# Keeping key products in SBUF across the steps of a bidirectional delta-rule recurrence, and scaling the states on ScalarE

## What was changed

Each latent block's key and query products are made once, for steps 0 and 1, and ScalarE copies them from PSUM into four SBUF tiles KK0 to KK3 of 128 x 1024 fp32 (`products_out`). For steps 2 and 3 TensorE makes no products, and VectorE multiplies the decays with the tiles in SBUF. ScalarE scales each state by its decay into a tile SD ahead of the update (`state_decay`, four 128x128 activations), so that the update on VectorE is a single addition of 128x512. The tiles lie over parts of the residual X and of the weight buffer RAW[0], so the load of the first half of X and one weight load (`refill(g0 + 10)`) are moved behind the last reads of the tiles. TensorE gets waits on the copies where it would write the same PSUM banks.

```diff
     msq=3, mss=1, mrt=2, mrr=1, mrb=2, map_=3, vtr=4, vte=4, ktr=4, kte=4->8, ... kk=9->5, ... sst=8->14
...
+        KK = [place(f"KK{b}", [P, H, 2, P], F32, w) for b, w in enumerate((r_raw, r_x, r_x + 4096, r_raw + 4096))]
+        SD = [place(f"SD{d}", [P, H, P], F32, (r_x + 8192, r_kd)[d]) for d in range(2)]
...
 (SyncE)
                     for s in range(PT_ - 2):
-                        if s % 2 == 0 and s // 2 + 1 < PT_ // 2 - 1:
+                        if s % 2 == 0 and s // 2 + 1 < PT_ // 2 - 2:
                             refill(g0 + s // 2 + 1)
...
-                    sp.dma_start(X[:, 0:4, :, :], t["xs"][:, 0:4] if l else t["xT"][:, 0:4]).then_inc(S["xa"], 16)
                     for i in range(2, NB):
                         sp.wait_ge(S["ke"], o["ke"] + 2 * i - 2)
                         sp.wait_ge(S["qe"], o["qe"] + 2 * i - 2)
                         gates_in(i)
+                    sp.wait_ge(S["cm"], o["cm"] + 8)
+                    sp.wait_ge(S["atm"], o["atm"] + 8)
+                    refill(g0 + 10)
+                    sp.wait_ge(S["sst"], o["sst"] + 11)
+                    sp.dma_start(X[:, 0:4, :, :], t["xs"][:, 0:4] if l else t["xT"][:, 0:4]).then_inc(S["xa"], 16)
...
 (ScalarE)
+                    def products_out(i, d):
+
+                        act.wait_ge(S["kk"], o["kk"] + 2 * i + d + 1)
+                        if i == 0 and d == 1:
+                            act.wait_ge(S["atm"], o["atm"] + 2)
+                        c, e = kk_bank(i, d)
+                        for a in range(2):
+                            last = nc.scalar.copy(KK[blocks[i][d]][:, 2 * a:2 * a + 2, :, :],
+                                                  bank(c + e * a).rearrange("p (h q c) -> p h q c", h=2, q=2))
+                        last.then_inc(S["kte"], 1)
+
+                    def state_decay(s, d):
+
+                        if s:
+                            act.wait_ge(S["sst"], o["sst"] + 4 * s)
+                        else:
+                            act.wait_ge(S["s0_in"], o["s0_in"] + 32)
+                        n = (blocks[s][d] * 2 + d) * H
+                        for h in range(H):
+                            last = nc.scalar.activation(SD[d][:, h, :], SS[d][:, h, :], ACT.Identity,
+                                                        scale=SMALL[:, 5, n + h:n + h + 1])
+                        last.then_inc(S["sst"], 1)
...
                     context_weights()
+                    products_out(0, 0)
                     context_turned()
+                    products_out(0, 1)
                     gate_less(1, 0)
-                    gate_less(1, 1)
                     context_norms_out()
                     corner_out(0)
                     inverse_out(0, 0)
+                    gate_less(1, 1)
                     gate_grown(1, 0)
                     gate_grown(1, 1)
                     inverse_out(0, 1)
+                    state_decay(0, 0)
                     gate_decay(1, 0)
+                    products_out(1, 0)
                     gate_decay(1, 1)
+                    state_decay(0, 1)
+                    products_out(1, 1)
...
                             inverse_out(i, n)
+                        if i < LB - 1:
+                            state_decay(i, 0)
+                            state_decay(i, 1)
...
 (VectorE)
                     def decayed(i, d, parts=(1, 0)):
 
                         v = 2 * i + d
-                        dve.wait_ge(S["kk"], o["kk"] + min(v + 1, 9))
+                        if i == LB or v == 1:
+                            dve.wait_ge(S["kk"], o["kk"] + min(v + 1, 5))
+                        else:
+                            dve.wait_ge(S["kte"], o["kte"] + min(v + 5, 8))
...
-                            if e == 1:
+                            if 1 < i < LB:
+                                last = nc.vector.tensor_tensor(out[d][:, :, :], KK[blocks[i][d]][:, :, q, :], x[d][:, :, :], ALU.mult)
+                            elif e == 1:
...
                     def state(s, d):
 
                         dve.wait_ge(S["su"], o["su"] + 2 * s + d + 1)
-                        for h in range(H):
-                            x = SS[d][:, h, :]
-                            last = nc.vector.scalar_tensor_tensor(out=x, in0=x, scalar=egt[:, blocks[s][d], d, h:h + 1],
-                                                                  in1=hb(4 * d + 1)[:, h, :], op0=ALU.mult, op1=ALU.add)
-                        last.then_inc(S["sst"], 1)
+                        dve.wait_ge(S["sst"], o["sst"] + 4 * s + 2)
+                        nc.vector.tensor_tensor(SS[d][:, :, :], SD[d][:, :, :], hb(4 * d + 1), ALU.add).then_inc(S["sst"], 1)
...
 (TensorE)
-                            pe.wait_ge(S["sst"], o["sst"] + 2 * s - 1 + d)
+                            pe.wait_ge(S["sst"], o["sst"] + 4 * s - 1 + d)
...
                     context_values()
+                    pe.wait_ge(S["kte"], o["kte"] + 5)
                     first_product(0, 0)
+                    pe.wait_ge(S["kte"], o["kte"] + 6)
                     key_state(0, 0)
...
                     for s in range(LB - 1):
                         i = s + 1
...
-                        key_products(i, 0)
+                        if i == 1:
+                            key_products(i, 0)
                         solve(s, 0)
                         solve(s, 1)
-                        key_products(i, 1)
+                        if i == 1:
+                            key_products(i, 1)
                         query_state(s, 0)
                         query_state(s, 1)
+                        if i == 1:
+                            pe.wait_ge(S["kte"], o["kte"] + 8)
                         first_product(i, 0)
```

More of the change, by code:

```diff
@@ L129 @@
     pads=3, p_out=PT_, tap=12, taps=12, conv=12, silu=12, csq=8, css=8, crt=2, crr=2, kdm=4, kde=4, kdw=272, gce=2, gcr=144, mke=1, mex=1, wi=2, leaf=1, wst=320, crb=8, chat=16,
-    msq=3, mss=1, mrt=2, mrr=1, mrb=2, map_=3, vtr=4, vte=4, ktr=4, kte=4,
+    msq=3, mss=1, mrt=2, mrr=1, mrb=2, map_=3, vtr=4, vte=4, ktr=4, kte=8,
     g_tr=1, g_cp=1, gate_e=2, gate_b=4, gate_mm=1, gate_t=3, gate_x=6,
-    ga=96, gb=64, dtm=10, dta=10, eg=8, de=10, dtn=10, ke=8, qe=8, qs=8, kk=9, cm=10, atm=10, u1=20, pm=10, pe_=10,
-    qm=10, um=20, xm=5, xt=10, ks=8, xs=8, ym=10, vn=10, vs=9, om=10, oa=8, su=8, sst=8,
+    ga=96, gb=64, dtm=10, dta=10, eg=8, de=10, dtn=10, ke=8, qe=8, qs=8, kk=5, cm=10, atm=10, u1=20, pm=10, pe_=10,
+    qm=10, um=20, xm=5, xt=10, ks=8, xs=8, ym=10, vn=10, vs=9, om=10, oa=8, su=8, sst=14,
     o_sq=5, o_rt=2, ors=2, o_dn=5, rr=5, rot=5, krc=5, pmm=9, pev=9, qrc=4,
@@ L1431, in _ @@
                             split_hi(g0 + 12)
-                            act.wait_ge(S["kk"], o["kk"] + 9)
+                            act.wait_ge(S["kk"], o["kk"] + 5)
                             attention_hi(0)
@@ L1463, in _ @@
                         nc.scalar.copy(SS[d][:, :, :], bank(4 + d).rearrange("p (h c) -> p h c", h=H)).then_inc(S["sst"], 1)
-                    act.wait_ge(S["sst"], o["sst"] + 2 * LB)
+                    act.wait_ge(S["sst"], o["sst"] + 14)
                     for d in range(2):
@@ L2990, in _ @@
                     own_turn(0)
-                    pe.wait_ge(S["sst"], o["sst"] + 2 * LB)
+                    pe.wait_ge(S["sst"], o["sst"] + 14)
                     own_turn(1)
```

## The computation

```python
def _gdn_chunked(q, k, v, g, beta, s0):
    ...
    decay = jnp.exp(jnp.where(incl, gc[..., :, None] - gc[..., None, :], -jnp.inf))
    kb = kc * bc[..., None]
    lower = jnp.where(strict, jnp.einsum('nbhik,nbhjk->nbhij', kb, kc) * decay, 0.0)
    rhs = jnp.concatenate([vc * bc[..., None], kb * jnp.exp(gc)[..., None]], axis=-1)
    sol = lax.linalg.triangular_solve(eye + lower, rhs, left_side=True, lower=True, unit_diagonal=True)
    u, w = sol[..., :DV], sol[..., DV:]
    intra = jnp.where(incl, jnp.einsum('nbhik,nbhjk->nbhij', qc, kc) * decay, 0.0)

    def step(S, inp):
        q_i, k_i, u_i, w_i, g_i, a_i = inp
        v_new = u_i - jnp.einsum('bhck,bhkv->bhcv', w_i, S)
        o_i = (jnp.einsum('bhck,bhkv->bhcv', q_i * jnp.exp(g_i)[..., None], S)
               + jnp.einsum('bhij,bhjv->bhiv', a_i, v_new))
        g_last = g_i[..., -1:]
        S = (S * jnp.exp(g_last)[..., None]
             + jnp.einsum('bhck,bhcv->bhkv', k_i * jnp.exp(g_last - g_i)[..., None], v_new))
        return S, o_i
    ...

def _deltanet(q, k, v, z, a_f, a_b, b_f, b_b, a_log, dt_bias, norm_g, s0_f, s0_b):
    ...
    o_f, s_f = _gdn_chunked(qn, kn, v, g_f, beta_f, s0_f)
    flip = lambda t: jnp.flip(t, axis=1)
    o_b, s_b = _gdn_chunked(flip(qn), flip(kn), flip(v), flip(g_b), flip(beta_b), s0_b)
    ...
```

## Where the time went without the edit

| quantity | before |
|---|---|
| time, median of 3 runs | 1798.57 us (1796.0 to 1802.94) |
| the profiled execution: own time, span | 1795.4 us, 1793.6 us |
| PE busy | 1730.5 us (96%) |
| DVE busy | 1263.6 us (70%) |
| ACT busy | 846.4 us (47%) |
| POOL busy | 521.8 us (29%) |
| chain that ended last | PE 82%, DVE 8%, DMA 3%, issue 3%, ACT 3% |
| granted TensorE clock, mean | 0.99 |

### One profiled run, no edit

One profiled execution on the slowest core, in us unless ns is written; L12 is line 12 of the kernel. 1 busy time (PEld: TensorE's weight loads), 2 busy tenths in 40 slices (PEclk: granted clock), 3 DMA queues, 4 the chain that ended last, 5 costly groups with the idle time before them and its releaser, 6 DMA issues.

```text
span 1793.6 us, 33484 instructions
## 1 busy us (share of the span) xinstructions
PE 1730.5 (96%) x13554; PEld 1649.8 (92%) x13554; DVE 1263.6 (70%) x2087; ACT 846.4 (47%) x1455; POOL 521.8 (29%) x418
## 2 busy tenths in 40 slices
PE   5999999999999999999999999999999999999997
PEld 2889996789999999999999999778899999999997
DVE  2688776798635776776665557668987777788885
ACT  1555427744342231322325653476446665756663
POOL 5000002174441140421551000215822323333235
PEclk9999999999999999999999999999999999999998
DMA  8653213023557779687527861651133677887662
GB/s 341 255 211 104 79 60 83 2 67 120 202 190 244 290 222 336 234 269 290 182 71 213 187 147 48 141 95 55 38 112 118 218 252 234 306 291 244 225 205 83
DMA packets 128037, 316.66 MB, mean 177 GB/s; under 512 B 37828, under 2 KB 64236, under 8 KB 108172
## 3 DMA queue, kind: packets, MB, share of 16 engines
q1 hardware_dynamic: 121740, 279.49, 44.6%
q0 software_dynamic: 4608, 33.56, 9.6%
q10 hardware_dynamic: 1536, 1.48, 0.2%
HBM read 286.01 MB, written 95.49 MB: 213 GB/s over the span
## 4 chain that ended last, share of the span: by engine, by line
PE 82%; DVE 8%; DMA 3%; issue 3%; ACT 3%; SPq 1%; POOL 0%; POOLq 0%; DVEq 0%; ACTq 0%
PE PS L2389 48%; PE PS L2458 19%; DMA ADA<-ada 1%; PE PS L2660 1%; PE PS L2748 1%; PE PS L2706 1%; PE PS L2685 1%; PE PS L2890 1%; PE PS L2674 1%; DVE MPR L1812 1%; PE PS L2526 1%; PE PS L2694 1%; PE PS L2898 1%; PE PS L2873 1%; PE PS L2860 1%
## 5 line engine op out<-in xcount | busy, mean ns | idle before, releaser
L2389 PE MATMUL PS<-HH,HI 128*128 128x320 f32 (+1 forms) x1280 | 299.9, 316 | 5.2 <-DVE HL L1561 5.2
L2389 PE MATMUL PS<-HL,HI 128*128 128x320 f32 (+1 forms) x1280 | 295.4, 312 | 0.0
L2389 PE MATMUL PS<-HH,LO 128*128 128x320 f32 (+1 forms) x1280 | 293.5, 310 | 0.0
L957 ACT CAST HI<-RAW 128x2048 fp32r<-128x2048 f32 x64 | 121.9, 1904 | 274.0 <-PE PS L2389 246.8
L2389 PEld LDWEIGHTS PS<-HH,HI 128*128 128x128 f32 x1280 | 215.3, 190 | 5.8 <-issue 5.7
L2389 PEld LDWEIGHTS PS<-HL,HI 128*128 128x128 f32 x1280 | 219.3, 191 | 0.0
L2389 PEld LDWEIGHTS PS<-HH,LO 128*128 128x128 f32 x1280 | 217.1, 190 | 0.0
L2458 PE MATMUL PS<-FB,WHL 128*128 128x320 f32 x1344 | 199.4, 309 | 5.3 <-DVE TMP L1689 2.4
L2458 PE MATMUL PS<-HB,WHL 128*128 128x322 f32 (+1 forms) x1344 | 202.5, 313 | 2.1 <-DVE TMP L1689 1.5
L2458 PEld LDWEIGHTS PS<-FB,WHL 128*128 128x128 f32 x1344 | 197.1, 188 | 7.6 <-DVE WHL L1606 5.4
L2458 PEld LDWEIGHTS PS<-HB,WHL 128*128 128x128 f32 x1344 | 201.7, 191 | 2.4 <-issue 2.4
(11 more groups left out here) (380 smaller groups left out, 2874.9 us busy)
## 6 DMA issues: line engine op xcount, KB each, us to landing
RAW<-ws SPq DMA_DIRECT2D x64, 1024.0 KB, 5.1
wp<-ws SPq DMA_DIRECT2D x32, 1024.0 KB, 8.2
RAWB<-wp SPq DMA_DIRECT2D x128, 256.0 KB, 4.0
WM<-adt SPq DMA_DIRECT2D x48, 512.0 KB, 9.2
RAWB<-ws SPq DMA_DIRECT2D x96, 256.0 KB, 3.9
FS<-hb SPq DMA_DIRECT2D x28, 640.0 KB, 8.6
ADA<-ada SPq DMA_DIRECT2D x16, 1024.0 KB, 7.8
wp<-ws POOLq DMA_DIRECT2D x16, 1024.0 KB, 10.1
```

Source lines behind the costliest of these rows:

```text
L957: nc.scalar.copy(HI[g % 2][:, :], RAW[g % 2][:, :]).then_inc(hi_ready, 1)
L2389: last = pe.matmul(bank(2 * u + a)[:, 0:e], w[:, cols], m[:, a * HT:a * HT + e], start=(k == 0 and f), stop=(k == KT - 1 and e_))
```

## Forecast, written ahead of the run

TensorE and VectorE were taken as both nearly full, 15.70 and about 14.7 us in 15.70 us a step. Terms summed to about 1.3 us a layer, 2.6 us in all (0.15%), giving 1796 us, range 1789 to 1802.

## On the chip

The kernel now needs 0.58% more time.

| quantity | before | after |
|---|---|---|
| time, median | 1797.34 us (1795.58 to 1802.94) | 1807.72 us (1806.64 to 1810.40) |
| ratio | 1 | 1.0058, 95% interval 1.0048 to 1.0068 |
| span of the profiled execution | 1793.6 us | 1806.1 us |
| PE busy | 1730.5 us | 1723.8 us |
| DVE busy | 1263.6 us | 1267.4 us |

The change makes the kernel slower by 10 us, or 0.58%.

A forecast was written before the change was run, and what follows sets the result against it.

The forecast's parts named there:

- Four products a step, half of them beside GpSimd, give back about 1 us: VectorE's products for steps 2 and 3, both operands from SBUF: about 1.2 us each beside GpSimd instead of 0.68.
- Taking products from TensorE pays down to where VectorE stands, up to 1 us a step: Steps 1 and 2: 3.8 us of TensorE's 15.7 go, gaining up to 1 us each from idle time of VectorE.
- The single addition frees 0.9 us in each of three steps: VectorE's state updates in steps 0, 1 and 2 go from 1.12 to 0.68 us, freeing 0.9 us in each step.
- ScalarE's copies and scaling cost about 0.9 us in step 0: Step 0: ScalarE's copies and scaling, some 1.2 us a piece, delay decays and lose about the 0.9 us the updates gain.
- The moved loads don't matter: The moved loads are needed only after the recurrence; no cost was set on them.

## Looking back

### Why the prediction was wrong

The prediction was 1796 us with a range up to 1802, no change within 0.5%; the kernel took 1807.72 us, 1.0058 times the time of before (1.0048 to 1.0068). In the profiled executions the recurrences of the two layers grew by 10.2 us, from 155.5 to 165.7.

**The main cause** is that VectorE's products for steps 2 and 3 read both operands from SBUF while GpSimd works. With everything else of the change in place, the products made for every step and read from PSUM, the kernel took 1799.17 us; with the same kernel reading the SBUF tiles it took 1806.87 us. In these two profiled executions the recurrences differ by 8.5 us, 5.3 of it in steps 1 and 2; the other 3.2 us lie in the tails, where TensorE stalled for a reason that was not tried.

The products of direction 1 went from 0.68 us to 1.15 and 1.52. By the times, an instruction of VectorE with two SBUF operands that starts beside a GpSimd instruction waits for its end: all 152 such products and mask additions in the traces end 0.55 to 0.59 us behind the GpSimd instruction that they meet, while a product with an operand in PSUM took 0.68 us beside GpSimd too. The additions of masks behind the products had two SBUF operands and met GpSimd before as well; they now start earlier in the instructions that they meet, with 1.21 and 1.00 us of them left instead of 0.40 and 0.59, and went from 0.95 and 1.14 to 1.76 and 1.55.

Reading the tiles for direction 1 alone made step 1 17.63 us instead of 15.7 to 16.0; reading them for direction 0 alone, where GpSimd idles, left step 1 at 15.7 and 16.3 us. The times of these two kernels are 1.0056 and 1.0030 times those of before, as against 1.0007 with no tile read: the 0.23% of direction 0 is not seen in the steps, and its cause is open. The Trainium skill says in "GPSIMD Engine Reference", section "Specifications", that GpSimd's SBUF interfaces are shared with VectorE and that VectorE's instructions with two SBUF inputs contend with it. The traces agree: 0.68 us alone, up to 1.76 us beside GpSimd, and GpSimd's scaling of the values 2.49 us instead of 2.04.

Point by point:

- *Four products a step, half of them beside GpSimd, give back about 1 us.* This is the step that failed, in what followed from it more than in its own size. Half of them is right, and the direct cost is 1.3 us (1.15 + 1.52 less twice 0.68). But VectorE runs its queue in order, and the two additions behind the products started earlier within GpSimd's instructions and waited another 1.2 us for them (1.76 + 1.55 less 0.95 + 1.14). That is 2.5 us a step on VectorE, against 0.9 from the update, where the prediction had the two about even.
- *Taking products from TensorE pays down to where VectorE stands, up to 1 us a step.* This failed too: it paid nothing. With only the products left out of the kernel before, step 1 went from 15.65 to 16.7 us and the whole kernel from 1798.55 to 1799.03 us (ratio 0.9996 to 1.0015). TensorE then waits in one piece, 3.0 us, for VectorE's last product; its granted clock, at full speed until then, falls to the lower level of 1.2 GHz, and the chain of small products behind it, which VectorE, ScalarE and GpSimd all wait for, comes late. In the changed kernel, where VectorE is later still, the gaps are 4.6 us in step 1 and 4.0 in step 2 of each layer, with the clock at the lower level for 6.8 and 3.4 us around and behind their ends, and TensorE's busy time fell by 6.7 us where 15 us of work had gone. The Trainium skill describes this in "TensorE: Matmul & The Clock Gate", section "HAM oscillation — how this bites in real kernels": work that waits between groups of matmuls can find the array at half clock each time. The traces agree: the granted clock was at its lower level around or behind the end of all eight of these gaps, 2.7 to 4.6 us long, in steps 1 and 2 of the two kernels.
- *The single addition frees 0.9 us in each of three steps.* The size on VectorE was right (1.12 to 0.68 us for each of two states), but it isn't time of the kernel: with this part alone the kernel took 1797.32 us beside 1798.55 (ratio 0.9982 to 1.0001), and a step stayed at 15.70 us, all of it busy time of TensorE. The sum took 1.3 us a layer, with no reason for just this part, out of savings on two engines that were each tied by the other.
- *ScalarE's copies and scaling cost about 0.9 us in step 0.* About right: the copies cost 1.9 us over both layers (1797.32 to 1799.17 us, not clear of the intervals), of which 0.9 us are waits ahead of the first step.
- *The moved loads don't matter.* Not settled. In the runs that had the copies, both moved loads and all products, the tails of the two recurrences were 0.7 to 3.9 us longer together, with five stalls of TensorE of 1.06 to 1.63 us for which the profile shows no releaser. Each of them ended 1.3 to 1.6 us after a 16 KB packet of the DMA queue for instructions had landed during or just behind those loads, which suggests that TensorE waited for its code; nothing was run to show it. With the load of X alone moved, and in the changed kernel, there is no such stall and the tail is that of before.

How the 10 us divide between the waits for GpSimd and TensorE's gaps with their slower clock is less firm than the main cause. By steps 1 and 2 of the profiled executions, reading the tiles costs 5.3 us and no longer making the products 4.0 us. By the measured times the second is near nothing, 1806.87 to 1807.72 us with overlapping intervals (ratios 1.0046 and 1.0058); in the profiled executions the tail without these products is 3.8 us shorter. That the products' removal brings nothing, though it takes 15 us of work from the busiest engine, is shown from both sides, by leaving them out of the kernel before and by putting them back into the changed one.

### What to carry to other kernels

Before a VectorE operand moves from PSUM to SBUF, look at what GpSimd does in the same stretch: here the product cost 0.68 us from PSUM always, and from SBUF 0.68 us with GpSimd idle and 1.15 to 1.52 us with GpSimd busy. The cost can be worked out: for 128x512 fp32 it is what is left of GpSimd's instruction at the start, plus 0.55 us. Where two engines are both full, a saving on one of them, by itself, was worth nothing here and turned into one long idle stretch with a lower granted clock behind it, so price the two together, or take the work where the idle time stays spread. Add up a step along the queues in order, since an operation that gets slower also moves the next ones to another place in the other engines' work.

### What the runs showed of the hardware

- The eight longest gaps in TensorE's work in steps 1 and 2 each came with half clock: gaps of 2.7 and 3.0 us with 3.4 us of it (the products left out of the kernel before), gaps of 4.0 us with 3.4 and of 4.6 us with 6.8 (the changed kernel). The fall came between 0.9 us before and 0.9 us after the end of the gap. In the kernel before, with the same matmuls and the products between them, the clock of these steps was 1.00 throughout.
- VectorE's instructions with two SBUF operands and GpSimd's take turns: of 128x512 fp32, VectorE's ended 0.55 to 0.59 us behind the GpSimd instruction that they met (152 of 152), and so took 0.68 to 1.76 us. Products with a PSUM operand took 0.68 us beside the same GpSimd work.
- The slowing goes both ways: two VS on GpSimd took 2.04 us beside products with a PSUM operand and 2.49 us beside those with two SBUF operands.
